# Modulation vectors of a two-layer diffusion trunk: summed over the contraction's chunks on VectorE in place of TensorE

**Trace summary.** The page is one execution under the profiler, slowest core; times in us unless marked ns, Lnnn a source line. Parts: engine busy times, 40 slices in busy tenths (PEclk is TensorE's granted clock), DMA queues, the critical chain, the costliest instruction groups (busy, mean ns, idle before and its releaser), DMA issues.

```text
span 1965.9 us, 27290 instructions
## 1 busy us (share of the span) xinstructions
PE 1932.4 (98%) x10403; PEld 1588.5 (81%) x10403; DVE 867.2 (44%) x1337; ACT 695.1 (35%) x1050; POOL 91.9 (5%) x153
## 2 busy tenths in 40 slices
PE   6999999999999999999999999999999999999998
PEld 4666678887888888666668888888888889999998
DVE  4522333236665355433333227333322487676554
ACT  2422233124434323322223115333321355445542
POOL 1011100000000001111110000000000000000000
PEclk9999999999999999999999999999999999999999
DMA  8667722333222223676753332333233244546652
GB/s 299 220 224 245 239 91 96 96 86 86 72 68 65 76 96 119 233 237 225 238 193 103 96 96 75 96 96 96 96 97 96 64 130 129 150 130 197 187 187 92
DMA packets 183071, 271.17 MB, mean 138 GB/s; under 512 B 25196, under 2 KB 146268, under 8 KB 183004
## 3 DMA queue, kind: packets, MB, share of 16 engines
q1 hardware_dynamic: 164572, 203.12, 33.1%
q0 software_dynamic: 18432, 67.12, 10.2%
HBM read 269.16 MB, written 1.05 MB: 137 GB/s over the span
## 4 chain that ended last, share of the span: by engine, by line
PE 95%; DVE 4%; DMA 0%; issue 0%; ACT 0%; POOL 0%; SPq 0%; DVEq 0%; ACTq 0%
PE ps L455 29%; PE ps L456 28%; PE ps L457 28%; PE ps L479 4%; DVE T L1102 1%; DVE hL L1109 1%; PE ps L556 1%; PE ps L697 1%; PE ps L570 1%; PE ps L515 1%; PE ps L491 1%; DMA xin<-in_ctx 0%; DVE wL L1032 0%; PE ps L509 0%; PE ps L511 0%
## 5 line engine op out<-in xcount | busy, mean ns | idle before, releaser
L1032 DVE TENSOR_TENSOR wL<-raw,wH 128x1024 fp32r<-128x1024 f32 x364 | 442.4, 1224 | 657.2 <-ACT wH L820 655.7
L455 PE MATMUL ps<-hH,wH 128*128 128x512 f32 (+1 forms) x1984 | 713.2, 359 | 1.4 <-DVE hL L1365 0.9
L457 PE MATMUL ps<-hH,wL 128*128 128x512 f32 (+1 forms) x1984 | 702.1, 354 | 0.0
L456 PE MATMUL ps<-hL,wH 128*128 128x512 f32 (+1 forms) x1984 | 702.0, 354 | 0.0
L820 ACT ACTIVATE wH<-raw 128x1024 fp32r<-128x1024 f32 x364 | 383.2, 1058 | 673.5 <-PE ps L457 668.2
L455 PEld LDWEIGHTS ps<-hH,wH 128*128 128x128 f32 x1984 | 374.9, 189 | 98.4 <-issue 45.9
L457 PEld LDWEIGHTS ps<-hH,wL 128*128 128x128 f32 x1984 | 373.4, 188 | 53.0
L456 PEld LDWEIGHTS ps<-hL,wH 128*128 128x128 f32 x1984 | 373.6, 188 | 49.2
L455 PE MATMUL ps<-GH,wH 128*128 (+2 forms) x704 | 254.8, 362 | 0.0
L456 PE MATMUL ps<-GL,wH 128*128 (+2 forms) x704 | 254.8, 362 | 0.0
L457 PE MATMUL ps<-GH,wL 128*128 (+2 forms) x704 | 254.8, 362 | 0.0
(11 more groups left out here) (138 smaller groups left out, 1392.7 us busy)
## 6 DMA issues: line engine op xcount, KB each, us to landing
raw<-in_ffn_wi SPq DMA_DIRECT2D x176, 512.0 KB, 3.6
raw<-in_ffn_wo SPq DMA_DIRECT2D x88, 512.0 KB, 3.5
adaA<-in_w_ada POOLq DMA_DIRECT2D x64, 512.0 KB, 4.5
adaB<-in_w_ada POOLq DMA_DIRECT2D x64, 512.0 KB, 4.7
raw<-in_w_in SPq DMA_DIRECT2D x60, 512.0 KB, 4.0
raw<-in_w_out SPq DMA_DIRECT2D x16, 512.0 KB, 3.6
ada0b<-in_w_ada SPq DMA_DIRECT2D x4, 1024.0 KB, 13.6
raw<-in_w_in SPq DMA_DIRECT2D x32, 128.0 KB, 2.7
```

The lines of the kernel that those rows point to most:

```text
L455: mm(dst, wa, ra, start=start, stop=False, **kw)
L456: mm(dst, wa, rb, start=False, stop=False, **kw)
L457: return mm(dst, wb, ra, start=False, stop=stop, **kw)
L1032: tt(wL[:, s, :], raw[:, s, :], wH[:, s, :].bitcast(F32), ALU.subtract).then_inc(lo_done, 1)
```

**Old kernel.**

- median of three runs: 1968.35 us (1966.72 to 1971.45)
- the profiled execution, its time and its span: 1967.58 us, 1965.9 us
- TensorE matmuls busy: 1932.4 us, 98%
- VectorE busy: 867.2 us, 44%
- ScalarE busy: 695.1 us, 35%
- chain that ended last: PE 95%, DVE 4%; line 479 (matmuls of the vectors) 4%, line 1102 and line 1109 (norm) 1% each
- mean DMA rate: 138 GB/s

**Reference program.**

```python
mod  = (c_act  @ w_ada + b_ada).reshape(B, N_MOD, 1, D_MODEL)   # w_ada: 1024 x 9216, float32, per layer
modc = (cc_act @ w_ada + b_ada).reshape(N_MOD, D_MODEL)
x = x + 0.5 * mod[:, 2] * swiglu(modulate(rmsnorm(x, norm_w[0]), mod[:, 0], mod[:, 1]), ffn1_wi, ffn1_wo)
h = modulate(rmsnorm(x, norm_w[1]), mod[:, 3], mod[:, 4])
# windowed attention with a context and a short convolution on h @ w_in, merged by gates
x = x + mod[:, 5] * gated_merge(o_attn, y_conv, zga, zgb, w_oa, w_ob, w_out)
x = x + 0.5 * mod[:, 8] * swiglu(modulate(rmsnorm(x, norm_w[2]), mod[:, 6], mod[:, 7]), ffn2_wi, ffn2_wo)
# the context tokens xc go the same way with modc
```

**Modification.** Vectors 2 to 17 are made in five batches of 4, 2, 4, 2 and 4. For each chunk of 128 rows of `w_ada`, VectorE multiplies the 128 x 1024 tile by the chunk's column of the conditioning and adds it to an accumulator, once for the latents and once for the context. After eight chunks TensorE adds the accumulator's partitions with four matmuls whose stationary is a one-hot column, so that each vector of a batch lands in a row of its own. One copy, one turn of four transposes and two additions follow per batch. The batches of four lie in the wi groups 1 to 8 of feed-forwards 0, 1 and 2, one tile behind each low half; their loops are written out. The batches of two lie in the first 16 pieces of wo of feed-forwards 0 and 1, and their sums, copy and turn lie in the norm after it, in place of filler matmuls. The tiles are loaded one at a time, four buffers ahead; two of the new buffers lie over the normed activations, which rest during wo.

```diff
-ADA_IN_FFN = {0: (2, 7, 1), 1: (9, 9, 0)}
+ADA_BATCHES = ((0, "wi", 2, 4), (0, "wo", 6, 2), (1, "wi", 8, 4), (1, "wo", 12, 2), (2, "wi", 14, 4))
+def ada_batch(f, which):
+    return next((b for b, (g, w, _, _) in enumerate(ADA_BATCHES) if (g, w) == (f, which)), None)
+def ada_before(b):
+    return sum(count for _, _, _, count in ADA_BATCHES[:b])
+def ada_ready(u):
+    if u < 2:
+        return 2
+    return 2 * (2 + next(b for b, (_, _, first, count) in enumerate(ADA_BATCHES) if first <= u < first + count))
...
+            def load_ada(b):
+                f, which, first, count = ADA_BATCHES[b]
+                name = "12"[f % 2]
+                if b == 0:
+                    pool.wait_ge(ada_used, 8)
+                elif which == "wi":
+                    pool.wait_ge(w_used, FIRST["wi" + name, f // 2])
                 else:
-                    pool.wait_ge(ada_used, i * 4 + need)
-                    src = w_ada[l, k * P:(k + 1) * P, bass.ds(i * D + j * D, D)]
-                pool.dma_start(ada[k % 4], src).then_inc(ada_loaded[k % 4], 16)
+                    pool.wait_ge(w_used, FIRST["wo" + name, f // 2])
+                for u in range(count):
+                    l, j = divmod(first + u, NMOD)
+                    for k in range(DC):
+                        n = DC * (ada_before(b) + u) + k
+                        if n >= 4:
+                            pool.wait_ge(acc_step, 2 * (n - 4) + 2)
+                        pool.dma_start((ada_wi if which == "wi" else ada_wo)[k % 4],
+                                       w_ada[l, k * P:(k + 1) * P, j * D:(j + 1) * D]).then_inc(ada_loaded[k % 4], 16)
...
+            load_ada(0)
+            load_ada(1)
             add_squares(1)
             add_squares(2)
-            with pool.Fori(0, NMOD) as i:
-                for k in range(DC):
-                    load_ada((1, 0), k, 9, i)
-            for v in range(3, 7):
+            load_ada(2)
+            load_ada(3)
+            add_squares(3)
+            load_ada(4)
...
+            def ada_turn(n):
+                pe.wait_ge(row_out, n + 1)
+                wait(pe, ada_out, n if n < 2 else 2 * n - 2)
                 for q in range(4):
                     last = nc.tensor.transpose(ps[6][:, q * P:(q + 1) * P], rowS[:, q * P:(q + 1) * P], ident)
                 last.then_inc(ada_T, 1)
+            def ada_reduce(src, steps, at, start=False):
+                pe.wait_ge(acc_step, steps)
+                for v in range(2):
+                    for h in range(2):
+                        g = 2 * v + h
+                        last = mm(ps[5][32 * g:32 * g + 4, :], oneh[:, at:at + 4],
+                                  src[:, v, h * TOK:(h + 1) * TOK], start=start, stop=True, skip_group_check=True)
+                last.then_inc(ada_red, 1)
+            def ada_reduce_late(b):
+                for u in range(2):
+                    ada_reduce(acc[:] if u == 0 else acc2[:], 2 * DC * (ada_before(b) + u + 1), 3 - u, start=(u == 0))
...
-                if v > 0:
+                if v in (1, 3):
+                    wait(pe, x_ready, x_count(v, 2))
+                    ada_reduce_late(v)
+                elif v > 0:
                     keep_busy(BUSY[1])
             def spread_roots(v):
...
-                if v < 6:
+                if v in (1, 3):
+                    ada_turn(2 + v)
+                elif v < 6:
                     keep_busy(BUSY[2])
             def norm_pe(v):
...
+                b = ada_batch(f, "wi")
+                group(0)
+                if b is None:
+                    with pe.Fori(1, GROUPS) as i:
+                        group(i)
                 else:
-                    group(0)
-                if g0 + count + 1 < GROUPS:
-                    with pe.Fori(g0 + count + 1, GROUPS) as i:
-                        group(i)
+                    pe.wait_ge(oneh_set, 1)
+                    pe.wait_ge(bank5_zero, f + 2)
+                    for p in range(4):
+                        group(2 * p + 1)
+                        group(2 * p + 2)
+                        ada_reduce(acc[:], 2 * DC * (ada_before(b) + p + 1), 3 - p, start=(p == 0))
+                    group(GROUPS - 2, 2 + b)
+                    group(GROUPS - 1)
                 n0 = FIRST["wo" + name, l]
-                if count:
-                    pe.wait_ge(ada_out, ada0 + count)
+                if b is not None:
+                    pe.wait_ge(ada_out, 2 * (b + 2))
...
+            def batch_rows(b):
+                dve.wait_ge(ada_red, ada_before(b + 1))
+                dve.wait_ge(ada_T, 2 + b)
+                nc.vector.tensor_copy(rowS[:], ps[5][:]).then_inc(row_out, 1)
+            def batch_evac(b):
+                _, _, first, count = ADA_BATCHES[b]
+                dve.wait_ge(ada_T, 3 + b)
+                part = ps[6][:].rearrange("p (q v h u) -> p v u h q", q=4, v=2, h=2)
+                at = V_BADA + DC * first
+                bias = VT[:, at:at + DC * count].rearrange("p (u h q) -> p u h q", u=count, h=2)
+                for v in range(2):
+                    dst = mod[:, first:first + count, :, v].rearrange("p u (h q) -> p u h q", h=2)
+                    tt(dst, part[:, v, 0:count], bias, ALU.add).then_inc(ada_out, 1)
+            def ada_tile(dst, src, n, reduced):
+                k = n % DC
+                dve.wait_ge(ada_loaded[k % 4], 16 * (n // 4 + 1))
+                if k == 0:
+                    wait(dve, ada_red, reduced)
+                for v in range(2):
+                    if k == 0:
+                        ts(dst[:, v, :], src, cact[:, v, k:k + 1], None, ALU.mult).then_inc(acc_step, 1)
+                    else:
+                        dve.wait_ge(acc_step, 2 * n - 1 + v)
+                        stt(dst[:, v, :], src, cact[:, v, k:k + 1], dst[:, v, :], ALU.mult, ALU.add).then_inc(acc_step, 1)
...
+                if v in (1, 3):
+                    batch_rows(v)
...
                         ada_evac(1)
+                        nc.vector.memset(ps[5][:], 0.0).then_inc(bank5_zero, 1)
...
+                    if v in (1, 3) and m == 2:
+                        batch_evac(v)
+                        if v == 3:
+                            nc.vector.memset(ps[5][:], 0.0).then_inc(bank5_zero, 1)
...
+                b = ada_batch(f, "wi")
+                def tile(j):
+                    if j is not None:
+                        ada_tile(acc, ada_wi[j % 4], DC * ada_before(b) + j, ada_before(b) + j // DC)
+                def group(i, j=None):
                     lo(n0, 2, i)
+                    tile(j)
                     lo(n0, 3, i)
+                    tile(None if j is None else j + 1)
                     product(f, t, i - 1)
-                    if ada0 is not None:
-                        ada_evac(ada0 - 1, i)
                     lo(n0, 4, i)
+                    tile(None if j is None else j + 2)
                     lo(n0, 5, i)
+                    tile(None if j is None else j + 3)
                 lo(n0, 4)
                 lo(n0, 5)
-                ada0, count, g0 = ADA_IN_FFN.get(f, (None, 0, 0))
-                if g0:
-                    group(1)
-                if count:
-                    with dve.Fori(g0 + 1, g0 + count + 1) as i:
-                        group(i, ada0 - g0)
-                if g0 + count + 1 < GROUPS - 1:
-                    with dve.Fori(g0 + count + 1, GROUPS - 1) as i:
+                if b is None:
+                    with dve.Fori(1, GROUPS - 1) as i:
                         group(i)
+                else:
+                    for u in range(4):
+                        group(2 * u + 1, DC * u)
+                        group(2 * u + 2, DC * u + 4)
+                    batch_rows(b)
+                    group(GROUPS - 2)
                 i = GROUPS - 1
                 lo(n0 + 4 * i + 2)
                 lo(n0 + 4 * i + 3)
                 product(f, t, i - 1)
+                if b is not None:
+                    batch_evac(b)
                 lo(n0 + 4 * i + 4)
                 lo(n0 + 4 * i + 5)
                 product(f, t, i)
                 n0 = FIRST["wo" + name, l]
-                with dve.Fori(0, FC // RING) as i:
-                    for j in range(RING):
-                        lo(n0, 2 + j, i)
...
+                    for j in range(FC // RING * RING):
+                        lo(n0 + 2 + j)
+                        if j < 2 * DC:
+                            ada_tile(acc if j < DC else acc2, ada_wo[j % 4], DC * ada_before(b) + j, ada_before(b))
```

**Effect.** The edit saved 3.2% of the run time.

The changed kernel takes 1905.32 us (median of four runs, 1903.05 to 1906.33), the kernel before 1967.53 us (median of four runs). The ratio is 0.9679, 95% interval [0.9662, 0.9695]: faster by 3.2%, about 62 us. The forecast was 1898 us, with a range of 1888 to 1914 us.

The account below looks back on a forecast made before the run. TensorE was taken to bound the kernel. Gains of 75 us (pairs) and 6 us (turns), less 8 us (sums) and 3 us (work near the norms), gave 70 us net: 1898 us forecast, range 1888 to 1914.

Parts of the forecast that it names:

- 64 pairs of chunks of `w_ada`: Feed-forward stages on TensorE: each pair costs the chain 1.18 us, so removing all 64 saves 75 us.
- VectorE's accumulations: VectorE gets 256 instructions over 128x1024, about 1.25 us each, 320 us in all, some 1,190 us of a shorter span.
- The forecast's strongest rival: Low halves queue behind accumulations; TensorE waits 1 us per tile, 128 us against 70 gained: 2026 us; slower given 0.04.
- the price of a sum over partitions: Between feed-forward groups: 12 sums of four matmuls return to TensorE, estimated at 0.7 us each, costing 8 us.
- 13 turns taken out from between matmuls: Of 16 four-transpose turns on TensorE, three stay between matmuls; removing the others saves at most 13 x 0.5 = 6 us.
- copies, small additions and memsets near the norms: Near the norms: two row copies of 0.69 us, small additions and memsets on VectorE cost 3 us together.
- the sums and turns that stand there in place of fillers: At the norms: four sums where filler matmuls kept TensorE busy and two turns moved into waits should cost little.

**Why the prediction was right, and where it was 7 us off.**

**The main cause.** Before, 64 pairs of chunks of `w_ada` went through TensorE between the matmuls of the feed-forwards, and TensorE is what the end waits for. Put back alone into the changed kernel, with no load, wait or copy, these matmuls cost 74.8 us by the ratios to the kernel before (0.9679 to 1.006), and in the traces the first and the second feed-forward grew by 36.88 and 36.69 us, 1.15 us a pair. The forecast had 75 us for them, read from the distance of the starts on both sides of one pair. The busy time of the group would have misled: put back, the 64 pairs are busy 66.6 us, 1.04 us each, which leaves out that the starts into and out of a pair lie 0.32 and 0.34 us apart where they are otherwise 0.227.

**VectorE's accumulations cost nothing, as forecast.** VectorE was busy 280 us more (1147.1 us for 867.2), where 320 us had been put. With 224 of its 256 new instructions cut to one column, the first and the third feed-forward took 384.36 and 374.06 us, against 384.34 and 374.11 us with them whole. The forecast's strongest rival, low halves of the weights that queue behind accumulations and hold TensorE, did not happen: even with the accumulations VectorE is idle 481.5 us ahead of low halves, 33.0 us of it in the 180 us from 60 to 240 us, where four vectors are accumulated. Of the 40 us below the forecast's 320 us some 16 come from the 32 first products, 0.75 us each where 1.25 us had been put, and some 12 from the row copies (18 before, 7 after, 0.69 us each) and additions that the change took away; the rest was not traced to its source. The Trainium skill, in the page "VectorE: DVE Perf Modes", section "The perf-mode tier table", gives a float32 `tensor_scalar` in SBUF 1227 ns for 2048 elements and a `tensor_tensor` 2293 ns. This trace has the same order and a smaller factor: 749 ns for a first product, a `tensor_scalar`, and 1225 ns for the subtraction that makes a low half, a `tensor_tensor`, both over 128x1024, a factor of 1.6 where the page has 1.9.

**The step that failed: the price of a sum over partitions.** After every eight chunks TensorE adds the accumulator's partitions with four matmuls. The forecast put 12 such sums at 0.7 us, 8 us in all, because a sum has four matmuls and the record of a pair showed eight. But the trace shows each of these float32 matmuls twice, and the pair too has four in the code. From the start of the last matmul before a sum to that of the second after it pass 1.63 us, where two steps would take 0.45 us; a pair shows the same 1.63 us. With the 12 sums cut to one matmul over 64 columns each, three feed-forwards gave back 0.78 us a sum, and 0.42 us a sum remained: 1.20 us for a full one. So the term is 12 x 1.20 = 14.4 us, 6.4 us more than forecast, and that is most of the 7 us.

**The smaller terms.** For 13 turns taken out from between matmuls the forecast had 6 us (13 x 0.5, which is 6.5). No run measured it by itself, but around a turn that stayed, the starts give 0.45 us, and 13 x 0.45 = 5.9 us. For copies, small additions and memsets near the norms it had 3 us, and next to nothing for the sums and turns that stand there in place of fillers. In the norm behind the first feed-forward, which has the sums and the turn of a batch of two, the way from the last matmul of the mean squares to the spread of the scale took 1.83 us for 1.42 us, and from there to the first matmul 2.74 us for 2.64 us: 0.5 us, and as much in the norm behind the second feed-forward. There VectorE's two additions and a memset also stand ahead of a low half that TensorE needed (timelines of VectorE and of TensorE after; in brackets the wait):

```profile
1133.90 0.25 DVE L1098 TENSOR_TENSOR mod<-ps,VT 128x16 f32<-128x16 f32 x2
1134.26 0.48 DVE L1189 MEMSET ps<- 128x512 f32 x1
1134.65 0.80 DVE L1159 SCALAR_TENSOR_TENSOR T<-X,normA,ps 128x256 f32<-128x256 f32 x2
1135.36 0.48 DVE L1166 SCALAR_TENSOR_TENSOR hL<-T,mod,hH 128x256 fp32r<-128x256 f32 x1
...
1135.31 0.40 PE L543 MATMUL ps<-hH,wL 128*128 128x512 f32 x1
1136.30 0.74 PE L547 MATMUL ps<-hL,wH 128*128 128x512 f32 x2 [0.59 <-DVE hL L1166]
```

The kernel before has no wait there; no run took the three instructions out. So this term is 1.0 + 0.6 = 1.6 us, half of what was put; by luck that hid some of what the sums cost more.

**The sum again, with what was measured.** 73.6 us for the pairs (36.88 + 36.69), 5.9 for the turns, less 14.4 for the sums, 1.6 for the norms, and 3.0 for TensorE's clock, below: 60.5 us. The profiled executions differ by 1965.9 - 1904.5 = 61.4 us; 0.9 us stays open. The forecast had 70 us, with nothing for the clock.

**What to carry to other kernels.**

Where TensorE is back to back, price what would be taken out or put in by the distance of the neighbours' starts, not by busy time, and count a float32 matmul by the code and not by its records. Work moved to an engine that waits for others is free as long as the pieces it makes for the bottleneck stay ahead; here the accumulations fitted into idle time, and cutting them only turned it back into waiting. Where TensorE waits on that engine, at a norm, two additions and a memset of 0.7 us together stand behind a wait of 0.59 us. A reduction that moves most of the work away still leaves its last step on the bottleneck, and that step cost as much as one of the four pairs that it stood for.

**What the runs showed of the hardware that was not expected.**

**TensorE's clock.** In the profiled execution after the change, the granted clock stood lower at the start for longer than before. Windows of the start before and after (window, length, TensorE busy, granted clock, DMA share, GB/s):

```profile
24.00:32.00 8.00, 8.00 (x55) 0.80 1.07 374
32.00:40.00 8.00, 4.70 (x23) 1.00 1.07 376
```

```profile
24.00:32.00 8.00, 8.00 (x42) 0.62 1.07 374
32.00:40.00 8.00, 5.78 (x29) 0.80 1.07 375
```

A value between 0.5 and 1 is a mix of the two levels, 1.2 and 2.4 GHz. Before the drop TensorE had been idle for the first 8 us and busy for 3.21 of the next 8 and 5.48 of the 8 after. The way to the first norm was 1.37 us longer than in the kernel before (30.70 us for 29.33). A second drop came at the norm between the first mixers and the second feed-forward. The same window after the change, and in the run with the accumulations cut to one column:

```profile
745.00:780.00 35.00, 34.86 (x175) 0.95 0.41 136
```

```profile
745.00:780.00 35.00, 34.89 (x182) 1.00 0.45 144
```

Against that run the mixers took 1.07 us more (337.44 us for 336.37) and the second feed-forward 0.59 us more (374.42 us for 373.83): 3.0 us in all. The code does not force either drop. The run with the 12 small sums, whose start has the same code as the changed kernel's, was busy 3.21 and 5.61 us in the same windows of the start and reached the first norm at 29.29 us, as the kernel before did, and it had no drop at the later norm. But the other two runs made from the changed kernel reached the first norm at 30.95 and 31.02 us, and of the kernel before there is one trace. So whether the change makes the longer drop at the start likelier stays open.

**A stretch with two speeds at one granted clock.** The fourth feed-forward, 256 tokens wide, took 193.84 to 194.32 us in three of the five profiled executions (the kernel before, the changed one, and that with the pairs put back) and 187.48 to 188.01 us in two (the accumulations cut to one column, and the small sums). Windows of it after the change, and in the run with the small sums:

```profile
1780.00:1820.00 40.00, 40.00 (x342) 1.00 0.60 184
```

```profile
1767.00:1807.00 40.00, 40.00 (x355) 1.00 0.61 187
```

In 40 us there are 342 matmuls in the one and 355 in the other, 0.117 and 0.113 us each, back to back, at a granted clock of 1.00 in both. The kernel before showed the slower one too (193.84 us), so it is not the change's doing; why it differs stays open. The two faster ones are the kernels whose vectors lack values, so the traces do not rule out that the values matter. But the times of one kernel differ by as much: with the pairs put back, four executions took 1973.4 to 1973.9 us, and two, the profiled one among them, 1979.7 and 1981.3 us. It is 6 us of a time, as much as the term that was mis-sized, and it is why the experiments are judged by stretches and not by their times alone.
